# Expert weights of a mixture-of-experts stage laid on SBUF partitions in neighbouring rows, with the other operands read at a step

## Chip, cores and metric

The kernel runs on one core of a Trainium2 chip. The metric is device time in microseconds (us); before the change the median of three runs is 3232.88 us (3232.8 to 3234.47).

## What is computed

One layer of a hybrid encoder for 384 tokens (256 of a new stream, 8 running streams of 16) with 2,048 channels, all in fp32: a projection that feeds two recurrent branches, their merge, a mixture of experts, and a gated per-layer embedding. The part that matters here is the mixture of experts:

```python
def expert_block(args):
    rows, e = args
    xb = x2[rows]                                        # tokens sent to expert e, 2048 channels
    hdn = jax.nn.silu(xb @ w_gate[e]) * (xb @ w_up[e])   # 512 hidden channels
    return hdn @ w_down[e]
```

There are 32 experts, and each token goes to two. Each expert has three matrices of 4 MB: `w_gate` and `w_up` of 2,048 rows by 512 columns (a row is 2 KB), `w_down` of 512 rows by 2,048 columns (a row is 8 KB). The other stages (`w_in`, `w_out_m`, `w_out_r`, `w_o`, `w_ple_gate`) are dense products.

## The kernel before, in words

One function, `hybrid_stream_step`, writes out one instruction stream per engine; semaphores alone order them. The stages follow each other: input projection and state-space branch (L1129), the second branch (L1199), the merge (L1224), the output projection (L1253), router, experts (L1290 on TensorE), the gated embedding (L1341).

**Expert stage.** The 32 experts are run in 16 pairs; an even expert is x = 0 and an odd one x = 1 of its pair. Every expert has 64 slots for tokens. All 128 slots of a pair are gathered at once by `pick_tokens` (L1291): for each block of 128 channels TensorE multiplies a slice of the normalised tokens (`xtok`, the stationary operand, 128 tokens by 128 channels) by a 0/1 matrix `pick`, summed over three token tiles. That is 16 blocks by 3 tiles, 48 calls, and the profile records two passes for each fp32 call, 96 in all. VectorE scales each result by the gain `g_ffn` on its way into `xe` (L1029). So a partition of `xe` holds a channel, and block k holds channels 128k to 128k + 127.

TensorE then runs for each expert: the gate product and the up product (L1314, 64 passes each), two transposes of the hidden rows (L1322), and the down product (L1332, 32 passes). Between the odd expert's up product and its transposes it runs `pick_tokens` for the next pair (L1318).

**Weights.** There is one buffer for each of gate, up and down, 32 KB in each partition, so each can be loaded again only when its last product is done. SP issues the loads in one order, gate, up, down of an expert after another, and waits ahead of each for the product that frees its buffer:

```python
for i, (dst, name) in enumerate(((w_gate, "w_exp_gate"), (w_up, "w_exp_up"), (w_down, "w_exp_down"))):
    sp.wait_ge(e_step, n * 4 + (1, 2, 4)[i])
    sp.dma_start(dst, a[name][0, ds(e, 1), :, :].rearrange("o (k p) c -> p (o k) c", p=128)).then_inc(ew_loaded[i], 16)
```

Row 128k + p lies on partition p, so a partition's rows lie 128 rows apart in memory. ScalarE evacuates the down product and stores it to HBM on its own DMA queue, two stores of 256 KB for each expert (L692). The first expert's loads are issued some 70 us ahead of its first product.

Of the kernel before, what the change touches and what calls it, by code (L numbers as in the profile page):

```python
# [8 lines left out]
D = 2048  # L9
KC = D // 128  # L10
# [21 lines left out]
FF = D // 4  # L32
# [11 lines left out]
P_GMIX, P_GFFN, P_GPLE, P_GSSM = 0, 16, 32, 48  # L44
# [10 lines left out]
def hybrid_stream_step(nc, a, outs, scr):  # L55
    fp32, i32 = mybir.dt.float32, mybir.dt.int32
    ALU, ACT, AX = mybir.AluOpType, mybir.ActivationFunctionType, mybir.AxisListType
    ds = bass.ds
# [4 lines left out]
    with ctx:  # L63
# [3 lines left out]
        def sem(name):  # L67
            return ctx.enter_context(nc.semaphore(name))
# [129 lines left out]
        ir32 = rr.take(NE)  # L198
        rcol = v3(rr.take(24 * NT), 24)
        rrow = rr.take(16)  # L200
        npass_i = rr.take(2).bitcast(i32)
        ridx = rr.take(2 * NT).bitcast(i32)
        eweight = v3(rr.take(2 * NT), 2)
# [20 lines left out]

        cg = [slot[i][:, h * D:(h + 1) * D] for i in (0, 1, 5) for h in range(2)]

        router_in, r_mm, r_lt, r_exp, r_step = sem("router_in"), sem("r_mm"), sem("r_lt"), sem("r_exp"), sem("r_step")
        rank_mm, pass_ready = sem("rank_mm"), sem("pass_ready")
        pick_ready = sem("pick_ready")
# [74 lines left out]
        def _(sp):  # L304
# [56 lines left out]
            def load_expert(e, n):  # L361

                for i, (dst, name) in enumerate(((w_gate, "w_exp_gate"), (w_up, "w_exp_up"), (w_down, "w_exp_down"))):
                    sp.wait_ge(e_step, n * 4 + (1, 2, 4)[i])
                    sp.dma_start(dst, a[name][0, ds(e, 1), :, :].rearrange("o (k p) c -> p (o k) c", p=128)).then_inc(ew_loaded[i], 16)


            sp.wait_ge(wo_mm, 27)
# [30 lines left out]
        def _(pool):  # L399
# [75 lines left out]
            pool.dma_start(w_r[:, :, EG:36], a["w_router_expert"][0].rearrange("(k p) c -> p k c", p=128)).then_inc(router_in, 16)  # L475
            pool.dma_start(rbias[:, 0:EG], a["b_router_group"][0].partition_broadcast(128)).then_inc(router_in, 16)
            pool.dma_start(rbias[:, EG:36], a["b_router_expert"][0].partition_broadcast(128)).then_inc(router_in, 16)
            pool.iota(ie32, pattern=[[1, NE]], base=0, channel_multiplier=0, allow_small_or_imprecise_dtypes=True).then_inc(consts_ready, 1)
            pool.iota(ir32, pattern=[[-1, NE]], base=100, channel_multiplier=0, allow_small_or_imprecise_dtypes=True).then_inc(consts_ready, 1)

# [239 lines left out]
        def _(dve):  # L720
# [279 lines left out]

            n_pass = dve.value_load(npass_i[0:1, 0:1], min_val=1, max_val=PASSES)
            dve.sem_inc(xe_evac, 2)
            mlink = Chain(dve, mch)
            with dve.Fori(0, n_pass) as p:
                mlink.loop(p, 13)

                for k in range(2):
                    expert, rank = R(12 + 2 * k), R(13 + 2 * k)
                    mlink(TS(R(17), rank, float(SLOTS), None, ALU.is_lt))
                    mlink(STT(R(17), rank, 0.0, R(17), ALU.is_ge, ALU.mult))  # L1010
                    mlink(TT(R(18), expert, rank, ALU.add))
                    mlink(TT(R(18), R(18), R(17), ALU.mult))
                    V.tensor_copy(ridx[:, k * NT:(k + 1) * NT], R(18))
                    mlink(TT(pweight[:, k, :], eweight[:, k, :], R(17), ALU.mult))
                    mlink(TS(rank, rank, float(SLOTS), None, ALU.subtract))

                def next_pick(q):

                    for t in range(NT):
                        last = TT(pick[:, t, :].rearrange("p (e s) -> p e s", s=SLOTS),  # L1020
                                  spread(rankm[:, t, ds(q * 2, 2)] if not isinstance(q, int) else rankm[:, t, 2 * q:2 * q + 2], SLOTS),
                                  spread_mid(iota64, 2), ALU.is_equal)
                    last.then_inc(pick_ready, 1)

                def next_tokens(n):

                    for b in range(4):
                        dve.wait_ge(xe_tr, n * 4 + b + 2)
                        TT(xe[:, 4 * b:4 * b + 4, :], v3(banks[4 + b % 2][:, :], 4),  # L1029
                           spread(pcol[:, P_GFFN + 4 * b:P_GFFN + 4 * b + 4], 128), ALU.mult).then_inc(xe_evac, 1)  # L1030

                next_pick(0)
                next_tokens(p * (PAIRS + 1))
                with dve.Fori(0, PAIRS) as q:

                    next_pick((q + 1) % PAIRS)
                    for x in range(2):
                        E = p * NE + 2 * q + x
                        dve.wait_ge(e_step, 4 * E + 4 + 2)
                        dve.wait_ge(gu_act, E + 2)  # L1040
                        TT(hrow[x], hrow[x], banks[2 * x + 1][:, 0:FF // 2], ALU.mult).then_inc(h_mul, 1)  # L1041
                        if x == 1:
                            next_tokens(p * (PAIRS + 1) + q + 1)
                        dve.wait_ge(h_tr, E + 1)
                        dve.wait_ge(e_step, 4 * E + 4)
                        V.tensor_copy(hid[x], v3(banks[2 * x + 1][:, FF // 2:FF], FC)).then_inc(gu_done, 1)  # L1046

                dve.wait_ge(pick_ready, p * (PAIRS + 1) + PAIRS + 1)
                mlink(TS(rankm, rankm, float(SLOTS), None, ALU.subtract))
                for n in range(2 * NT):  # L1050
                    k, t = n % 2, n // 2
                    dve.wait_ge(comb_in[n], p * 16 + 16)
                    STT(x_res[:, t, :], cg[n], pweight[:, k, t:t + 1], x_res[:, t, :], ALU.mult, ALU.add).then_inc(comb_done, 1)
                    dve.wait_ge(comb_done, p * (2 * NT) + 2 * NT + n + 2)
                mlink.end(1, 13)
# [22 lines left out]
        def _(pe):  # L1078
# [211 lines left out]
            with pe.Fori(0, n_pass) as p:  # L1290
                def pick_tokens(n):  # L1291

                    pe.wait_ge(pick_ready, n + 1)
                    for b in range(4):
                        pe.wait_ge(xe_evac, n * 4 + b + 1)
                        for q4 in range(4):
                            for t in range(NT):
                                last = mm(banks[4 + b % 2][:, q4 * 128:(q4 + 1) * 128], xtok[t][:, (4 * b + q4) * 128:(4 * b + q4 + 1) * 128],  # L1298
                                          pick[:, t, :], start=(t == 0), stop=(t == NT - 1))
                        last.then_inc(xe_tr, 1)  # L1300

                pick_tokens(p * (PAIRS + 1))
                with pe.Fori(0, PAIRS) as q:
                    for x in range(2):
                        E = p * NE + 2 * q + x

                        pe.wait_ge(xe_evac, (p * (PAIRS + 1) + q) * 4 + 4 + 2)
                        pe.wait_ge(gu_done, E + 1)

                        for i, w in enumerate((v3(arena[:, 0:2 * SLABF], KC), v3(arena[:, 2 * SLABF:4 * SLABF], KC))):  # L1310
                            pe.wait_ge(ew_loaded[i], 16 * E + 16)
                            for k in range(KC):
                                for h in range(2):
                                    last = mm(banks[2 * x + i][h * SLOTS:(h + 1) * SLOTS, 0:FF // 2], xe[:, k, x * SLOTS:(x + 1) * SLOTS],  # L1314
                                              w[:, k, h * (FF // 2):(h + 1) * (FF // 2)], start=(k == 0), stop=(k == KC - 1))
                            last.then_inc(e_step, 1)
                        if x == 1:
                            pick_tokens(p * (PAIRS + 1) + q + 1)  # L1318

                        pe.wait_ge(h_mul, E + 1)  # L1320
                        for c in range(2):
                            last = tr(banks[2 * x + 1][:, FF // 2 + c * 128:FF // 2 + (c + 1) * 128], hrow[x][:, c * 128:(c + 1) * 128], ident)  # L1322
                        last.then_inc(h_tr, 1)
                        pe.wait_ge(gu_done, E + 2)
                        pe.wait_ge(ew_loaded[2], 16 * E + 16)
                        wd = v3(arena[:, 4 * SLABF:6 * SLABF], FC)
                        for j in range(2):
                            pe.wait_ge(dn_free, 2 * E + j + 1)
                            for n in range(FC):
                                f = (n % 2) * 2 + n // 2  # L1330
                                for h in range(2):
                                    last = mm(banks[6 + j][h * SLOTS:(h + 1) * SLOTS, :], hid[x][:, n, :],  # L1332
                                              wd[:, f, (2 * j + h) * 512:(2 * j + h + 1) * 512], start=(n == 0), stop=(n == FC - 1))
                            last.then_inc(e_step, 1)
# [50 lines left out]
```

## Time and profile before

| | us |
|---|---|
| median of three runs | 3232.88 |
| span of the profiled execution, first to last instruction (the only time recorded for it) | 3231.3 |
| TensorE busy with products (90% of the span) | 2907.9 |
| VectorE, ScalarE, GpSimd busy | 585.5, 345.4, 51.0 |
| mean granted TensorE clock | 0.955 of 2.4 GHz |

The span is that of one profiled execution; 1.6 us lie between it and the median. Busy shares are means over stages that have different limits, so each stage has to be read by itself. A granted clock of 1.00 is 2.4 GHz; the lower level is 1.2 GHz, and a share between the two is a stretch that had both.

### The profile page before, as it was taken

What the parts mean: (1) busy time and instruction counts of PE and PEld (TensorE: products, weight loads), DVE (VectorE), ACT (ScalarE), POOL (GpSimd) and SP (SyncE); (2) the same over time, 40 slices, a digit from 0 to 9 for tenths busy, and PEclk for the clock granted to TensorE, in tenths of its full rate; (3) what the DMA queues carried; (4) which work ended last, traced back from release to release, by engine and by line L of the source; (5) the groups of instructions that cost most, each with busy time, mean ns of one, the idle gap of its engine ahead of it and who ended that gap; (6) DMA issues with size and microseconds to landing.
All of it is one profiled execution on the core that took longest, in us unless ns stands there. A gap on an engine that the chain in (4) does not pass through costs nothing.

```text
span 3231.3 us, 34069 instructions
## 1 busy us (share of the span) xinstructions
PE 2907.9 (90%) x14086; PEld 1892.7 (59%) x14086; DVE 585.5 (18%) x1118; ACT 345.4 (11%) x573; POOL 51.0 (2%) x76
## 2 busy tenths in 40 slices
PE   3989899999999999999999968888888888887697
PEld 2556565555555555555558865555545554554586
DVE  3243424224433000000000030000000000010311
ACT  2121121212222000000000010000000000000101
POOL 1000000000000000000000000000000000000000
PEclk8999999999999999999999969999999999999799
DMA  6252443322323333333333249999999999998422
GB/s 140 84 163 70 144 133 107 114 91 84 110 84 104 104 104 100 96 95 98 103 131 119 69 153 391 401 392 399 400 399 400 397 397 398 402 397 311 149 78 91
DMA packets 359592, 646.61 MB, mean 200 GB/s; under 512 B 7789, under 2 KB 196709, under 8 KB 340261
## 3 DMA queue, kind: packets, MB, share of 16 engines
q1 hardware_dynamic: 340944, 600.06, 52.0%
q0 software_dynamic: 6528, 27.54, 3.1%
q10 hardware_dynamic: 12090, 18.62, 1.6%
q8 instruction: 19, 0.31, 0.0%
q14 instruction: 11, 0.08, 0.0%
HBM read 616.16 MB, written 30.04 MB: 200 GB/s over the span
## 4 chain that ended last, share of the span: by engine, by line
PE 79%; DMA 14%; DVE 4%; issue 1%; ACT 1%; ACTq 0%; DVEq 0%; POOL 0%; POOLq 0%; SPq 0%
PE bank L1236 20%; PE bank L1135 13%; DMA arena<-in_w_exp_up_dram 12%; PE bank L1314 11%; PE bank L1206 8%; PE bank L1298 6%; PE bank L1348 5%; PE bank L1259 5%; PE bank L1332 4%; PE bank L1100 1%; DVE arena L886 1%; PE bank L1190 1%; DMA arena<-in_conv_r_w_dram 1%; PE bank L1350 1%; DMA arena<-in_state_ssm_dram 1%
## 5 line engine op out<-in xcount | busy, mean ns | idle before, releaser
L1236 PE MATMUL bank<-arena 128*128 128x384 f32 x2048 | 660.6, 486 | 0.0
L1314 PE MATMUL bank<-arena 128*64 128x256 f32 x4096 | 489.8, 402 | 109.6 <-DMA arena<-in_w_exp_up_dram 67.5
L1236 PEld LDWEIGHTS bank<-arena 128*128 128x128 f32 x2048 | 389.1, 190 | 271.4
L1314 PEld LDWEIGHTS bank<-arena 128*64 128x64 f32 x4096 | 313.2, 145 | 296.3 <-DMA arena<-in_w_exp_up_dram 74.7
L1135 PE MATMUL bank<-arena 128*128 128x384 f32 x1280 | 416.3, 488 | 0.0
L1135 PEld LDWEIGHTS bank<-arena 128*128 128x128 f32 x1280 | 243.9, 191 | 170.0 <-issue 3.3
L1206 PE MATMUL bank<-arena 128*128 128x384 f32 x1024 | 331.7, 486 | 3.0 <-ACT arena L570 3.0
L1206 PEld LDWEIGHTS bank<-arena 128*128 128x128 f32 x1024 | 194.3, 190 | 140.0 <-ACT arena L570 4.9
L1332 PE MATMUL bank<-arena 128*64 128x512 f32 x1024 | 230.1, 602 | 28.7 <-DVE arena L1046 25.1
L1298 PE MATMUL bank<-arena 128*128 128x128 f32 x1632 | 189.2, 278 | 9.2 <-DVE arena L1020 9.2
L1298 PEld LDWEIGHTS bank<-arena 128*128 128x128 f32 x1632 | 186.0, 194 | 15.5 <-issue 15.5
L1348 PE MATMUL bank<-arena 128*128 128x256 f32 x768 | 172.0, 383 | 1.1 <-DVE arena L745 1.1
L1259 PE MATMUL bank<-arena 128*128 128x256 f32 x768 | 167.7, 382 | 3.4 <-DMA arena<-in_w_o_dram 3.4
L1332 PEld LDWEIGHTS bank<-arena 128*64 128x64 f32 x1024 | 73.9, 138 | 164.4 <-issue 164.4
L1041 DVE TENSOR_TENSOR arena<-arena,bank 128x256 f32<-128x256 f32 x32 | 13.5, 421 | 819.9 <-PE bank L1314 819.9
L1259 PEld LDWEIGHTS bank<-arena 128*128 128x128 f32 x768 | 147.0, 191 | 24.0 <-issue 3.6
L1348 PEld LDWEIGHTS bank<-arena 128*128 128x128 f32 x768 | 147.4, 192 | 21.9 <-issue 1.5
L689 ACT ACTIVATE arena<-bank 128x512 f32<-128x512 f32 x64 | 38.2, 597 | 719.0 <-PE bank L1332 719.0
L1100 PE MATMUL bank<-arena 128*128 128x128 f32 x144 | 31.2, 406 | 53.5 <-DVE arena L742 53.5
L1029 DVE TENSOR_TENSOR arena<-bank,arena 128x512 f32<-128x512 f32 x68 | 47.1, 692 | 144.6 <-PE bank L1298 144.6
L922 DVE TENSOR_TENSOR arena<-arena,bank 128x384 f32<-128x384 f32 x16 | 8.9, 554 | 310.8 <-PE bank L1236 310.8
L1100 PEld LDWEIGHTS bank<-arena 128*128 128x128 f32 x144 | 27.9, 217 | 57.4 <-DVE arena L742 57.4
(287 smaller groups left out, 1350.5 us busy)
## 6 DMA issues: line engine op xcount, KB each, us to landing
arena<-in_w_exp_gate_dram SPq DMA_DIRECT2D x32, 4096.0 KB, 20.1
arena<-in_w_exp_up_dram SPq DMA_DIRECT2D x32, 4096.0 KB, 23.3
arena<-in_w_exp_down_dram SPq DMA_DIRECT2D x32, 4096.0 KB, 22.8
arena<-in_w_in_dram SPq DMA_DIRECT2D x48, 2048.0 KB, 8.3
arena<-in_w_out_m_dram SPq DMA_DIRECT2D x8, 2048.0 KB, 8.1
arena<-in_w_out_r_dram SPq DMA_DIRECT2D x8, 2048.0 KB, 8.1
arena<-in_w_o_dram SPq DMA_DIRECT2D x8, 2048.0 KB, 8.2
expert_rows<-arena ACTq DMA_DIRECT2D x64, 256.0 KB, 6.9
```

The source lines that it names most:

```text
L689: A(yrow[:, j, :], banks[6 + j][:, :], ACT.Copy).then_inc(dn_free, 1)
L886: link(V.reciprocal(la_, la_))
L1029: TT(xe[:, 4 * b:4 * b + 4, :], v3(banks[4 + b % 2][:, :], 4), spread(pcol[:, P_GFFN + 4 * b:P_GFFN + 4 * b + 4], 128), ALU.mult).then_inc ...
L1100: last = tr(banks[b][:, 128 * q:128 * q + 128], staging(n)[:, (4 * b + q) * 128:(4 * b + q + 1) * 128], ident)
L1135: last = mm(banks[(m + c) % 2][:, 0:T], w[:, k, c * 128:(c + 1) * 128], xnT[:, k, :], start=(k == 0), stop=(k == KC - 1))
L1206: last = mm(banks[m % 2][:, 0:T], slab[s % 2][:, k, c * 128:(c + 1) * 128], xnT[:, k, :], start=(k == 0), stop=(k == KC - 1))
L1236: last = mm(banks[2 * s + cc][:, 0:T], slab[s % 2][:, k, cc * 128:(cc + 1) * 128], rhs[:, k, :], start=(k == 0), stop=(k == KC - 1))
L1259: last = mm(banks[3 * s + t][:, 0:SLAB], mixed[:, k, t * 128:(t + 1) * 128], slab[s][:, k, :], start=(k == 0), stop=(k == KC - 1))
L1298: last = mm(banks[4 + b % 2][:, q4 * 128:(q4 + 1) * 128], xtok[t][:, (4 * b + q4) * 128:(4 * b + q4 + 1) * 128], pick[:, t, :], start=(t = ...
L1314: last = mm(banks[2 * x + i][h * SLOTS:(h + 1) * SLOTS, 0:FF // 2], xe[:, k, x * SLOTS:(x + 1) * SLOTS], w[:, k, h * (FF // 2):(h + 1) * ( ...
L1332: last = mm(banks[6 + j][h * SLOTS:(h + 1) * SLOTS, :], hid[x][:, n, :], wd[:, f, (2 * j + h) * 512:(2 * j + h + 1) * 512], start=(n == 0) ...
L1348: mm(bank[:, 0:SLAB], xn2T[:, k, t * 128:(t + 1) * 128], slab[s][:, k, :], start=(k == 0), stop=(k == KC - 1))
```

## The change

Gate and up: partition p now gets rows 16p to 16p + 15, which lie next to each other, 32 KB in one run. Down: partition p gets rows 2p and 2p + 1 of each half of the 512, two runs of 16 KB. The contraction of a product runs over partitions and blocks, so what meets the weights has to be laid out alike: block k of `xe` now holds channels k, 16 + k, 32 + k, ..., and `pick_tokens` takes its stationary slice of `xtok` with a step of 16 elements (64 bytes); the transposes of the hidden rows take theirs with a step of 2 (8 bytes). The gain comes in the same order from a new tile `gffn_p`, loaded by GpSimd's queue after the router's parameters; VectorE waits for it once, before the expert stage.

```diff
@@ tiles
+        gffn_p = rr.take(KC)
+        gffn_in = sem("gffn_in")
@@ load_expert (SP)
-                    sp.dma_start(dst, a[name][0, ds(e, 1), :, :].rearrange("o (k p) c -> p (o k) c", p=128)).then_inc(ew_loaded[i], 16)
+                    w = a[name][0, ds(e, 1), :, :]
+                    if i < 2:
+                        w = w.rearrange("o (p k) c -> p (o k) c", p=128)
+                    else:
+                        w = w.rearrange("o (h p c) d -> p (o h) c d", h=2, p=128)
+                        dst = dst.rearrange("p (h c) d -> p h c d", h=2)
+                    sp.dma_start(dst, w).then_inc(ew_loaded[i], 16)
@@ GpSimd, after L477
+            pool.dma_start(gffn_p, a["g_ffn"][0].rearrange("(p k) -> p k", k=KC)).then_inc(gffn_in, 16)
@@ VectorE, after L1002
+            dve.wait_ge(gffn_in, 16)
@@ next_tokens (VectorE, L1029)
-                           spread(pcol[:, P_GFFN + 4 * b:P_GFFN + 4 * b + 4], 128), ALU.mult).then_inc(xe_evac, 1)
+                           spread(gffn_p[:, 4 * b:4 * b + 4], 128), ALU.mult).then_inc(xe_evac, 1)
@@ pick_tokens (TensorE, L1298)
-                                last = mm(banks[4 + b % 2][:, q4 * 128:(q4 + 1) * 128], xtok[t][:, (4 * b + q4) * 128:(4 * b + q4 + 1) * 128],
+                                last = mm(banks[4 + b % 2][:, q4 * 128:(q4 + 1) * 128], xtok[t][:, 4 * b + q4:D:KC],
@@ transposes of the hidden rows (TensorE, L1322)
-                            last = tr(banks[2 * x + 1][:, FF // 2 + c * 128:FF // 2 + (c + 1) * 128], hrow[x][:, c * 128:(c + 1) * 128], ident)
+                            last = tr(banks[2 * x + 1][:, FF // 2 + c * 128:FF // 2 + (c + 1) * 128], hrow[x][:, c:FF // 2:2], ident)
```

## Rows read from the trace of the kernel before

**Rows 1.** The page: rate in 40 slices of the span, and the chain's shares.

```profile
GB/s 140 84 163 70 144 133 107 114 91 84 110 84 104 104 104 100 96 95 98 103 131 119 69 153 391 401 392 399 400 399 400 397 397 398 402 397 311 149 78 91
...
PE 79%; DMA 14%; DVE 4%; issue 1%; ACT 1%; ACTq 0%; DVEq 0%; POOL 0%; POOLq 0%; SPq 0%
PE bank L1236 20%; PE bank L1135 13%; DMA arena<-in_w_exp_up_dram 12%; PE bank L1314 11%; PE bank L1206 8%; PE bank L1298 6%; PE bank L1348 5%; PE bank L1259 5%; PE bank L1332 4%; PE bank L1100 1%; DVE arena L886 1%; PE bank L1190 1%; DMA arena<-in_conv_r_w_dram 1%; PE bank L1350 1%; DMA arena<-in_state_ssm_dram 1%
```

**Rows 2.** Windows: the merge, the expert stage, and one pair of experts.

```profile
core 0: us, PE busy (x) PEld busy (x) DVE busy (x) ACT busy (x) POOL busy (x), PEclk, DMA share, GB/s
...
1017.00:1678.00 661.00, 661.00 (x2054) 389.42 (x2053) 60.96 (x84) 34.20 (x48) 0.00 (x0) 1.00 0.31 96
...
1929.00:2978.70 1049.70, 901.72 (x6720) 565.75 (x6720) 80.28 (x178) 70.44 (x111) 0.00 (x0) 0.95 1.02 390
...
2190.65:2255.93 65.28, 55.50 (x423) 35.07 (x420) 4.97 (x11) 4.44 (x7) 0.00 (x0) 0.97 1.04 400
```

**Rows 3.** Chain that ended last, over one pair: start us, us, what.

```profile
2227.92 8.81 PE bank L1314 x64
2236.73 10.93 PE bank L1298 x96
...
2248.84 7.09 PE bank L1332 x32
2255.93 13.83 PE bank L1314 x128
...
2269.78 23.68 DMA arena<-in_w_exp_up_dram
```

**Rows 4.** Timeline of SP's queue over that pair: start us, us, DMA issued.

```profile
2213.32 5.54 SPq L365 DMA_DIRECT2D arena<-in_w_exp_down_dram  x1
...
2236.77 2.51 SPq L365 DMA_DIRECT2D arena<-in_w_exp_up_dram  x1
2255.96 0.37 SPq L365 DMA_DIRECT2D arena<-in_w_exp_down_dram  x1
```

**Rows 5.** DMA view: 2228.2 to 2236.7 (down), 2238.5 to 2247.5 (gate), 79 to 83.

```profile
DMA packets 452, 3.58 MB, mean 421 GB/s; under 512 B 8, under 2 KB 8, under 8 KB 18
...
DMA packets 1710, 3.49 MB, mean 387 GB/s; under 512 B 8, under 2 KB 8, under 8 KB 1710
...
DMA packets 124, 1.38 MB, mean 346 GB/s; under 512 B 0, under 2 KB 0, under 8 KB 17
...
q1 hardware_dynamic: 107, 1.31, 93.8%
```

**Rows 6.** Timeline, first loads after the queue stood empty, and the product behind them.

```profile
1937.42 0.41 SPq L365 DMA_DIRECT2D arena<-in_w_exp_gate_dram  x1
1944.12 0.38 SPq L365 DMA_DIRECT2D arena<-in_w_exp_up_dram  x1
...
1964.46 8.81 PE L1314 MATMUL bank<-arena 128*64 128x256 f32 x64 [4.65 <-DMA arena<-in_w_exp_up_dram]
```

**Rows 7.** Line 1298 (duration ns min/median/max), and its first gather in the chain.

```profile
L1298 PEld LDWEIGHTS bank<-arena x1632: 186/192/333, 1915.5 to 2970.6; 128*128 128x128 f32 x182
L1298 PE MATMUL bank<-arena x1632: 274/275/577, 1915.5 to 2970.7; 128*128 128x128 f32 x182
...
1915.54 13.47 PE bank L1298 x96
```

**Rows 8.** Small VectorE operations by line: duration ns min/median/max, elements.

```profile
L947 DVE TENSOR_TENSOR arena<-arena x1: 171/171/171, 1896.9 to 1896.9; 128x12 f32<-128x12 f32 x1
...
L991 DVE TENSOR_TENSOR arena<-arena x2: 257/258/259, 1908.2 to 1909.5; 128x96 f32<-128x96 f32 x2
...
L894 DVE TENSOR_TENSOR arena<-arena x4: 211/212/214, 767.2 to 1038.6; 128x32 f32<-128x32 f32 x4
```

**Rows 9.** GpSimd's queue at the router's loads, and the page on ScalarE's stores.

```profile
1691.22 0.55 POOL L477 DMA_DIRECT2D arena<-in_b_router_expert_dram  x1
...
expert_rows<-arena ACTq DMA_DIRECT2D x64, 256.0 KB, 6.9
```

## The prediction, made before the changed kernel ran

> **What bounds the kernel now.** I read the page's slices first. Most of the span moves some 100 GB/s; twelve slices stand at 391 to 402 GB/s, and 12% of the chain is waits for `w_exp_up` [rows 1]. So there are two kinds of stage, and the windows show them: in the merge TensorE is busy all the time and the DMA engines 0.31; in the expert stage the DMA share is 1.02 and TensorE is busy 901.72 of 1049.70 us [rows 2]. Only the expert stage loads what the change touches, so all of the effect must lie there.
>
> One pair of experts takes 65.28 us [rows 2]. The chain over it shows how it closes [rows 3]: the odd expert's up weights land, its up product takes 8.81 us, the gather for the next pair 10.93, the down product 7.09, then the next even expert's gate and up products 13.83, and then TensorE waits for the next odd up weights, 23.68 us after their issue. The wait is for a queue that never empties. After the odd up weights come the odd down, the even gate and the even up weights; the next even down load is issued at 2255.96, right when the odd down product frees its buffer [rows 4], while the even up load, issued at 2236.77, is still under way: by the rates of the next part it ends near 2259.5. So the queue has some 3.5 us to spare there, and nowhere less. Two limits lie close together: the bytes (65.3 us) and a loop through TensorE that contains the gather.
>
> **The transfers.** Two stretches that hold one kind of load: 452 packets for 3.58 MB (8 KB, down) at 421 GB/s, 1,710 for 3.49 MB (2 KB, gate) at 387 [rows 5]. A matrix of 4.194 MB so takes 9.96 and 10.84 us; four of the one and two of the other are 63.3, and the four stores of a pair take the other 2.0, 0.5 each. Over 16 engines a 2 KB packet costs 84.7 ns and an 8 KB packet 311.3, thus 36.9 ns per KB and 10.9 fixed. Carried on, 16 KB and 32 KB runs give 436 and 440 GB/s, 9.6 and 9.5 us. No load of the trace has such runs; the longest are 12.2 KB (107 packets, 1.31 MB), in a stretch with other queues at 346 GB/s [rows 5], 12.1 us for 4 MB, but that load reads the same 12 KB for every partition. So the ends are 9.5 and 12.1; I take 9.7 for all six, next to the single-load rows, with 9.96 as the likely upper end. By bytes alone a pair drops to 65.28 − 4 × 1.14 − 2 × 0.26 = 60.2 us.
>
> That the runs do merge is likely: the 12.2 KB packets come from eight neighbouring rows of 1.5 KB that the load names separately.
>
> **The gather.** This is what pays. 96 passes in 10.93 us are 113.9 ns apart, and each loads 128 columns of `xtok`; a load is recorded at 192 ns and overlaps the product before it [rows 3, 7]. Now the columns lie 64 bytes apart. No TensorE read in the trace steps so. The ends: no cost (113.9 ns), and the price of a step elsewhere. VectorE has such operands: line 894 reads and writes 32 elements 64 bytes apart and takes 212 ns; lines 947 and 991, whose elements lie together, take 171 for 12 and 258 for 96, 1.04 ns per element, which makes 192 for 32 [rows 8]. The step costs 20 ns over 32 elements, 1.67 ns for each instead of 1.04. If a stepped element costs 1.67 ns on TensorE's port too, 128 columns take 214 ns, the loads set the pace, and a gather takes 96 × 214 = 20.5 us. If only the ratio 1.6 carries over, it takes 17.6.
>
> The Trainium skill ("SBUF — State Buffer", section "Door 1: The DMA port swizzle") says that SBUF is read in lines of 16 bytes, that full bandwidth needs at least two hits on a line, and that every new line is paid for. That speaks against the step of 64 bytes, one hit per line, and not against the transposes' step of 8. Rows 8 agree in sign; no row shows it for TensorE. What a new line costs it does not say; with a second access for every column (an estimate) a gather would be 21.9 us and the sum some 24 us above mine, and without the rule the sum would be that of the first rival.
>
> I take 20.5 us, because the measured rows with this very step show a price and no row shows its absence. It lies on TensorE's path in the loop.
>
> **The loop after.** From odd up landing to odd up landing: up product 7.1 (13.83 for two in a row [rows 3], and 0.2 for a first load that nothing hides; the longer 8.81 followed a wait of 4.65 us [rows 6], and with transfers of 9.7 behind a 7.1 us gate product the wait is 2.6), gather 20.5, transposes and copies 1.2 (from the end of the gather to 2248.84 [rows 3]), down product 7.1: 35.9 us. Only then is the even down load issued, behind it the odd gate and up loads: 3 × 9.7 = 29.1, and two stores, 1.0. By now the queue is empty: three loads were there from the odd up landing on, 29.1 us, and 35.9 have passed. A restart costs more than bytes: the first loads after an empty queue were issued at 1937.42 and both were in at 1964.46, 27.0 us for 21.7 of bytes and 1.0 of stores, 4.3 over [rows 6]. I take 3.0, since part of that may belong to short packets; the ends are 2 and 4.3. The loop is 69.0 us against 65.3.
>
> **The sum.** 15 loops at +3.7 are +55.5. The first two loads of the stage are 2.3 faster. The last pair's stretch after its up weights grows by 9.6 − 1.7 = 7.9. The first gather, 13.47 us with nothing beside it [rows 7], grows by 9.6. Together +70.7, on the span of 3231.3 with the 1.6 that lies around it to the median: 3304 us. Restarts of 2 and 4.3 with transfers of 9.7 and 9.96 make 3289 to 3334.
>
> **At nothing:** the load of `gffn_p` (one more DMA on GpSimd's queue, 0.55 us of issue like its neighbour's [rows 9]; its first reader is VectorE's gain behind the first gather, which starts at 1915.54 [rows 7], over 220 us later, so VectorE's wait finds it done and holds nothing up; the output projection hides the 0.55 us, which is what it costs without that cover); the gain itself, the same instruction on another tile; the transposes, two loads per expert at a step of 8 bytes that no row prices; at the full price found above for 64 bytes (0.1 us a load) they would be +6 us over 32 experts, at no price nothing. SP's issues of 2.51 and 5.54 us [rows 4] should shrink to 0.4 with fewer packets; SP has only waits behind them. ScalarE's stores (6.9 us to landing [rows 9]) will stand behind packets of 1.2 us and land later; their next reader comes an expert later, over 20 us, and the cover goes only if they take three times as long. If the loop is longer, the next thing late is the odd gate load.
>
> **Rivals.**
> 1. *The step is free on TensorE.* For: a weight load's time is hidden behind products in most lines. Against: rows 8. Then the gather stays at 10.93, the loop is 26.3 + 29.1 + 1.0 + up to 4.3, at most 60.7, the bytes 60.2, so 60.4: −4.9 × 15 − 2.3 − 1.7 = −77, 3156; with 9.96 for the transfers 3177. I put it at 3165. The decision point between this and the forecast: the sum moves 17 us for each us of a gather, so it is zero at 16.3 us, 170 ns a load. (The skill's "TensorE: Matmul & The Clock Gate", section "LDWEIGHTS (loading the stationary operand)", makes a weight load a matter of its column count alone, which would be this rival; no row shows a load with a step.)
> 2. *Only the ratio carries over*, 17.6 us: the loop is 66.1, +0.8 × 15 + 9 = +21, 3254.
> 3. *Long runs are slow or don't merge.* At 346 GB/s the bytes of a pair are 74.6 and the sum +150 or more, 3385; unmerged runs with the slow gather give a loop of 71.4, near 3345. For: the 12.2 KB row. Against: its source is one place for all partitions.
>
> **Chances.** Forecast 0.48, rival 1 0.33, rival 2 with all between 0.15, rival 3 0.04. Within 0.2% (6.5 us, about what a measurement here can tell) falls only part of rival 2: 0.03. Faster is rival 1 and the shorter gathers of rival 2: 0.38. Slower is the rest: 0.59. The range must hold both signs: from 3160, inside rival 1's stretch, to 3325, leaving out rival 3 and the ends. The likeliest case alone has 3289 to 3334.
>
> **What would show it.** Line 1298: a weight load near 300 ns and a gather near 20 us on the chain (right), or 192 and 11 (rival 1). The expert stage: packets of 16 and 32 KB, a rate above 421 GB/s within a transfer, but a mean below 400 and a DMA share below 1, with the even down load issued after the even up load landed. The prediction is wrong if the gather keeps its length, or if the rate within transfers doesn't rise.

## The result, and the profile of the changed kernel

The changed kernel takes 3333.35 us (median of 4 runs, 3328.64 to 3340.15) against 3232.84 before: 1.031 times as long, 95% interval 1.030 to 1.033. Slower was forecast, by 71 us; it is 100, and the time lies 8 us above the range. Times here and below are medians of fast runs: one run of the step with short runs (5387.6 us) and one of the step in half of the calls (6197.3 us) were in a slow state and are left out. The profiled span went from 3231.3 to 3331.5 us, and both executions stand 1.5 to 1.9 us below their medians.

The page of the changed kernel, the lines that answer to [rows 1]:

```profile
GB/s 141 77 158 104 129 128 105 98 102 81 107 105 78 101 101 101 101 101 101 101 155 101 151 259 326 376 375 373 376 377 318 373 375 374 379 372 264 149 85 88
...
PE 81%; DMA 12%; DVE 4%; issue 1%; ACT 1%; ACTq 0%; DVEq 0%; POOL 0%; POOLq 0%; SPq 0%
PE bank L1246 20%; PE bank L1145 12%; PE bank L1324 11%; PE bank L1308 11%; DMA arena<-in_w_exp_up_dram 9%; PE bank L1216 8%; PE bank L1269 5%; PE bank L1358 5%; PE bank L1342 3%; DVE arena L895 1%; PE bank L1110 1%; PE bank L1200 1%; DMA arena<-in_conv_r_w_dram 1%; PE bank L1360 1%; DMA arena<-in_state_ssm_dram 1%
```

Line numbers grew by nine or ten: the gather is now L1308, the gate and up products L1324, the down product L1342. The gather's share of the chain went from 6% to 11%, the wait for the up weights from 12% to 9%, and the plateau of the rate from 400 to 375 GB/s. Each load is faster, as shown below, and the stage as a whole still moves less.

Windows of the changed kernel: the stage, one pair, and the wait and the product behind it (columns as in [rows 2]):

```profile
core 0: us, PE busy (x) PEld busy (x) DVE busy (x) ACT busy (x) POOL busy (x), PEclk, DMA share, GB/s
...
1938.30:3081.00 1142.70, 1050.48 (x6718) 726.86 (x6720) 80.27 (x178) 70.46 (x111) 0.00 (x0) 0.98 0.85 358
...
2040.30:2112.03 71.73, 65.81 (x420) 45.44 (x420) 4.97 (x11) 4.44 (x7) 0.00 (x0) 0.98 0.86 366
...
2109.08:2112.03 2.95, 0.00 (x0) 0.00 (x0) 0.00 (x0) 0.38 (x1) 0.00 (x0) 1.00 0.87 371
2112.03:2120.85 8.82, 8.82 (x65) 5.35 (x65) 0.00 (x0) 0.00 (x0) 0.00 (x0) 0.81 1.01 429
...
2051.00:2069.50 18.50, 18.50 (x87) 18.50 (x86) 2.08 (x3) 0.00 (x0) 0.00 (x0) 1.00 0.98 425
2071.00:2079.50 8.50, 8.05 (x44) 3.23 (x46) 0.92 (x4) 1.19 (x2) 0.00 (x0) 1.00 0.00 0
```

A pair took 65.28 us with the DMA engines always busy and now takes 71.73 at a share of 0.86. The last line shows where the rest went: for 8.5 us nothing moves at all.

The chain that ended last, over that pair (start us, us, what):

```profile
2040.28 8.81 PE bank L1324 x64
2049.10 21.18 PE bank L1308 x96
...
2071.45 7.09 PE bank L1342 x32
2078.53 13.83 PE bank L1324 x128
2092.39 19.61 DMA arena<-in_w_exp_up_dram
```

and SP's queue at its beginning:

```profile
2029.55 0.38 SPq L373 DMA_DIRECT2D arena<-in_w_exp_down_dram  x1
2037.56 0.34 SPq L373 DMA_DIRECT2D arena<-in_w_exp_gate_dram  x1
2049.14 0.33 SPq L373 DMA_DIRECT2D arena<-in_w_exp_up_dram  x1
```

These three, issued by 2049.14, land by 2070.2, and the next load can only be issued when the odd down product ends, at 2078.5. Against [rows 3] the gather is 10.25 us longer; against [rows 4] an issue takes 0.33 to 0.38 us where two took 2.51 and 5.54.

The loads themselves did what they should. The DMA view of 2050.9 to 2059, one gate load, beside [rows 5]:

```profile
DMA packets 112, 3.67 MB, mean 453 GB/s; under 512 B 0, under 2 KB 0, under 8 KB 0
```

112 packets for 3.67 MB are 32 KB each, so the runs did merge. (The mean of so few packets is coarse; over 18.5 us the window above has 425 GB/s with two loads and the gap between landings in it. In the trace's landing times an even up matrix follows its gate matrix in 9.71 us, where it was 10.82: 432 GB/s.)

The gather's line, beside [rows 7]:

```profile
L1308 PEld LDWEIGHTS bank<-arena x1632: 291/311/315, 1917.0 to 3073.1; 128*128 128x128 f32 x182
L1308 PE MATMUL bank<-arena x1632: 351/381/578, 1917.0 to 3073.2; 128*128 128x128 f32 x182
```

A weight load went from 192 to 311 ns, and 96 passes from 10.93 to 21.18 us: 220.6 ns a pass instead of 113.9.

### The profile page after: what moved, and what is told of

The parts are those of the page before. It is cut to its first block, busy times and chain, and to the rows that moved or that the text cites. A ratio compares the mean times of both kernels' runs of the same rounds, so it can differ in the third digit from the quotient of the medians.

```text
span 3331.5 us, 34070 instructions
## 1 busy us (share of the span) xinstructions
PE 3063.1 (92%) x14086; PEld 2058.9 (62%) x14086; DVE 585.5 (18%) x1118; ACT 345.4 (10%) x573; POOL 51.4 (2%) x77
## 4 chain that ended last, share of the span: by engine, by line
PE 81%; DMA 12%; DVE 4%; issue 1%; ACT 1%; ACTq 0%; DVEq 0%; POOL 0%; POOLq 0%; SPq 0%
PE bank L1246 20%; PE bank L1145 12%; PE bank L1324 11%; PE bank L1308 11%; DMA arena<-in_w_exp_up_dram 9%; PE bank L1216 8%; PE bank L1269 5%; PE bank L1358 5%; PE bank L1342 3%; DVE arena L895 1%; PE bank L1110 1%; PE bank L1200 1%; DMA arena<-in_conv_r_w_dram 1%; PE bank L1360 1%; DMA arena<-in_state_ssm_dram 1%
## 5 line engine op out<-in xcount | busy, mean ns | idle before, releaser
L1246 PEld LDWEIGHTS bank<-arena 128*128 128x128 f32 x2048 | 389.1, 190 | 271.4
L1324 PE MATMUL bank<-arena 128*64 128x256 f32 x4096 | 477.2, 395 | 56.2 <-DMA arena<-in_w_exp_up_dram 45.7
L1324 PEld LDWEIGHTS bank<-arena 128*64 128x64 f32 x4096 | 308.6, 142 | 235.0 <-DMA arena<-in_w_exp_up_dram 53.0
L1308 PE MATMUL bank<-arena 128*128 128x128 f32 x1632 | 360.8, 383 | 9.2 <-DVE arena L1030 9.2
L1308 PEld LDWEIGHTS bank<-arena 128*128 128x128 f32 x1632 | 357.6, 312 | 15.5 <-issue 15.5
L1145 PEld LDWEIGHTS bank<-arena 128*128 128x128 f32 x1280 | 243.9, 191 | 170.0 <-issue 3.3
L1216 PEld LDWEIGHTS bank<-arena 128*128 128x128 f32 x1024 | 194.6, 190 | 140.6 <-ACT arena L579 4.9
L1342 PE MATMUL bank<-arena 128*64 128x512 f32 x1024 | 226.8, 595 | 26.4 <-DVE arena L1056 26.4
L1342 PEld LDWEIGHTS bank<-arena 128*64 128x64 f32 x1024 | 73.1, 137 | 158.0 <-issue 158.0
L1269 PEld LDWEIGHTS bank<-arena 128*128 128x128 f32 x768 | 147.9, 193 | 24.2 <-issue 3.6
L1358 PEld LDWEIGHTS bank<-arena 128*128 128x128 f32 x768 | 145.8, 190 | 21.1 <-issue 1.3
L1110 PE MATMUL bank<-arena 128*128 128x128 f32 x144 | 31.1, 406 | 54.2 <-DVE arena L751 54.2
L1110 PEld LDWEIGHTS bank<-arena 128*128 128x128 f32 x144 | 28.0, 217 | 58.2 <-DVE arena L751 58.2
## 6 DMA issues: line engine op xcount, KB each, us to landing
arena<-in_w_exp_gate_dram SPq DMA_DIRECT2D x32, 4096.0 KB, 16.3
expert_rows<-arena ACTq DMA_DIRECT2D x64, 256.0 KB, 12.5
```

Source lines behind the costliest of these rows:

```text
L1110: last = tr(banks[b][:, 128 * q:128 * q + 128], staging(n)[:, (4 * b + q) * 128:(4 * b + q + 1) * 128], ident)
L1145: last = mm(banks[(m + c) % 2][:, 0:T], w[:, k, c * 128:(c + 1) * 128], xnT[:, k, :], start=(k == 0), stop=(k == KC - 1))
L1216: last = mm(banks[m % 2][:, 0:T], slab[s % 2][:, k, c * 128:(c + 1) * 128], xnT[:, k, :], start=(k == 0), stop=(k == KC - 1))
L1246: last = mm(banks[2 * s + cc][:, 0:T], slab[s % 2][:, k, cc * 128:(cc + 1) * 128], rhs[:, k, :], start=(k == 0), stop=(k == KC - 1))
L1269: last = mm(banks[3 * s + t][:, 0:SLAB], mixed[:, k, t * 128:(t + 1) * 128], slab[s][:, k, :], start=(k == 0), stop=(k == KC - 1))
L1358: mm(bank[:, 0:SLAB], xn2T[:, k, t * 128:(t + 1) * 128], slab[s][:, k, :], start=(k == 0), stop=(k == KC - 1))
```

## The experiments

The length of a pair below is the mean over 15, from one landing of odd up weights to the next, in the trace's landing times, for one profiled execution of each kernel. The last column is the ratio to runs of the kernel before taken along with it (medians 3230.9 to 3233.9 us).

| kernel | gather us | pair us | time us | against before |
|---|---|---|---|---|
| before | 10.93 | 65.77 | 3232.8 | |
| changed | 21.18 | 71.56 | 3333.4 | 1.031 (1.030 to 1.033) |
| long runs, no step | 10.93 | 62.31 | 3167.6 | 0.979 (0.977 to 0.981) |
| step, short runs | 21.17 | 75.27 | 3389.7 | 1.048 (1.045 to 1.050) |
| step in half the calls | 16.05 | 64.84 | 3226.6 | 0.998 (0.997 to 0.9995) |
| step of 2, 4, 8 | 11.52, 22.66, 23.07 | 62.32, 72.20, 72.54 | 3177, 3347, 3355 | one run each |
| changed, clock kept up | 21.17 | 70.16 | 3313.4 | 1.025 (1.023 to 1.027) |
| tokens reordered once | 10.93 | 61.77 | 3176.5 | 0.982 (0.980 to 0.984) |
| reordered, clock kept up | 10.93 | 62.21 | 3176.3 | 0.982 (0.980 to 0.985) |
| reordered, gather later | 10.93 | 61.79 | 3164.2 | 0.978 (0.976 to 0.980) |

**Long runs without the step.**

```diff
-  xtok[t][:, 4 * b + q4:D:KC],
+  xtok[t][:, (4 * b + q4) * 128:(4 * b + q4 + 1) * 128],
```

> The changed kernel with the gather's slices taken in neighbouring columns again (step 1); the long runs of the loads, the gain and the transposes stay as changed. The gathered channels then don't meet the weights' rows, so the expert stage computes other numbers with the same instructions. Theory (the stepped weight loads of the gather set the pace, and the loads themselves became faster): a gather is back at 10.9 us, a matrix stays at 9.7 us, a pair takes 60.2 us by bytes, at most 61.4 by the loop (8.8 + 10.9 + 1.2 + 7.1 and the 33.4 from the even down load's issue to the odd up landing); 3145 to 3165 us in all. Rival (the long runs are at fault: the stage's mean rate fell from 390 to 358 GB/s and the stores wait behind packets of 1.2 us): a pair stays near 71 us, above 3300.

3167.6 us. The rival is out by over 130 us; the theory's upper end was passed by 2.5, and a pair, at 62.31 us, is above the 61.4 that was its most. The chain of this kernel:

```profile
2146.85 8.81 PE bank L1324 x64
2155.66 10.93 PE bank L1308 x96
...
2167.76 7.09 PE bank L1342 x32
2174.85 13.83 PE bank L1324 x128
...
2188.70 20.62 DMA arena<-in_w_exp_up_dram
```

The gather is back at 10.93, and the other products of this stretch have the lengths they had. So the long runs with no step to pay for are worth 66 us.

**The step with short runs.** The same line of the kernel before, changed the other way round.

> The kernel before with the step of 16 elements in the gather alone; loads, gain and transposes as before. The gathered channels don't meet the weights' rows, so the expert stage computes other numbers with the same instructions. Theory: a gather of 21.2 us, the loop is 38.3 plus two transfers of 10.84 and one of 9.96, stores 1.0 and a restart of 3.3 to 4.3, so 74.2 to 75.2 us a pair; 15 loops, the first gather and the last stretch make +144 to +159, 3377 to 3392 us. Rival (long runs at fault): the loads hide the longer gather, a pair stays near 65.8 us and only the first gather's 8 us show, 3240 to 3250.

3389.7 us, within the theory's stretch, and a pair of 75.27, at its upper end. The step alone costs 156 us; 156 − 66 is 90, near the 100 of both together. The two edits don't add exactly, since the bytes bound a pair in some of these kernels and the loop in others.

**The step in half of the calls.**

```diff
-  xtok[t][:, 4 * b + q4:D:KC],
+  xtok[t][:, 4 * b + q4:D:KC] if b < 2 else xtok[t][:, (4 * b + q4) * 128:(4 * b + q4 + 1) * 128],
```

> The changed kernel with the step in 24 of the gather's 48 calls (the first two of four banks) and neighbouring columns in the others; the expert stage computes other numbers with the same instructions. Theory: a gather of 16.0 us, a loop of 8.8 + 16.0 + 1.2 + 7.1 + 33.4 = 66.6 us, +12 over 15 loops, -3.5 for the first loads, +7.5 for the first gather and the last stretch: 3243 to 3255 us, near no change. Rival (the step breaks the order of loads and products as such, whatever its length): near 3290 or the changed kernel's 3333.

3226.6 us. The gather is 16.05 us as worked out, halfway, and the time is close to no change (the prediction's decision point was a gather of 16.3 us), so the cost is one of length and not of order. It lies 16 us below the theory's stretch, and the chain says why:

```profile
2093.92 7.13 PE bank L1324 x64
2101.05 16.05 PE bank L1308 x96
```

The odd up product takes 7.13 us here, not the 8.81 that the expectation had taken over from the changed kernel. With 7.13 the loop is 64.9 us; 64.84 was measured.

**The granted clock.** In the changed kernel the 2.95 us ahead of that product have a granted clock of 1.00 and the product itself 0.81, which is part of it at 1.2 GHz (windows above). In the kernel with half of the step a wait of the same length leaves it at 1.00; the wait and the product in one pair of that kernel:

```profile
2090.90:2093.92 3.02, 0.07 (x2) 0.00 (x0) 0.00 (x0) 0.38 (x1) 0.00 (x0) 1.00 0.84 355
2093.92:2101.05 7.13, 7.13 (x65) 4.58 (x65) 0.00 (x0) 0.00 (x0) 0.00 (x0) 1.00 1.01 429
```

The waits are 2.89 to 3.02 us in the changed kernel and 2.89 to 3.00 us here, in 15 pairs each; behind them the product took 8.81 us every time in the one and 7.13 every time in the other. So in the changed kernel the wait was filled with products that nothing reads:

```diff
+  if x == 1 and i == 1:
+      for _ in range(11):
+          mm(banks[3][:, FF // 2:FF // 2 + 128], ident, ident, start=True, stop=True)
   pe.wait_ge(ew_loaded[i], 16 * E + 16)
```

> The changed kernel with 11 products of the identity by itself (128 columns, two passes each, 2.5 us, into a part of a bank that is free) between the odd expert's gate and up products, where TensorE waits 2.97 us. Theory (the up product takes 8.81 us instead of 7.13 because the granted clock drops after the wait): the clock stays at 1.00, the up product is 7.13, a pair 69.9 us instead of 71.6, 15 x 1.7 + 1.7 = 27 us less, 3300 to 3312. Rival (the product is long because loads land in the same memory meanwhile, or because its first weight loads stand in a queue): it stays at 8.81, and the time at 3333.

3313.4 us, 20 below the changed kernel and just above the theory's 3312, with the product at 7.13 in the timeline:

```profile
2182.51 2.72 PE L1323 MATMUL bank<-arena 128*128 128x128 f32 x22
2185.50 7.13 PE L1327 MATMUL bank<-arena 128*64 128x256 f32 x64 [0.27 <-DMA arena<-in_w_exp_up_dram]
```

The product is at 7.13 us in all 16 pairs: the clock was the cause of the longer product. A pair lost 1.40 of the 1.7 us on the mean.

**Other steps.** The gather's slices with steps of 2, 4 and 8 elements:

```diff
-  xtok[t][:, 4 * b + q4:D:KC],
+  xtok[t][:, (4 * b + q4) // s * 128 * s + (4 * b + q4) % s:(4 * b + q4) // s * 128 * s + 128 * s:s],
```

> The changed kernel with a step of 2 elements (8 bytes) in the gather; the expert stage computes other numbers with the same instructions. Theory (two elements of one 16-byte line in a row are read at full rate, as the Trainium skill's page says): a pass stays at 113.9 ns, a gather at 10.9 us, 3160 to 3175 us in all. Rival (any step costs: the transposes, at this step, have weight loads of 205 ns instead of 142): a pass of 150 ns or more, a gather of 14.5 us or more, above 3190.

> The changed kernel with a step of 4 elements (16 bytes) in the gather; the expert stage computes other numbers with the same instructions. Theory (one element of each line): as with the step of 16, 220.6 ns a pass, 21.2 us a gather, 3325 to 3340 us. Rival (the cost grows with the step): between step 2 and step 16, 13 to 18 us a gather, 3190 to 3290.

> The changed kernel with a step of 8 elements (32 bytes) in the gather; the expert stage computes other numbers with the same instructions. Theory: as with the step of 16, 21.2 us a gather, 3325 to 3340 us. Rival (the cost grows with the step): 16 to 20 us a gather, 3240 to 3315.

The gather's weight loads with a step of 2 elements (duration ns min/median/max):

```profile
L1308 PEld LDWEIGHTS bank<-arena x1632: 193/196/331, 1914.8 to 2915.0; 128*128 128x128 f32 x182
```

With a step of 4:

```profile
L1308 PEld LDWEIGHTS bank<-arena x1632: 307/330/332, 1917.0 to 3085.4; 128*128 128x128 f32 x182
```

With a step of 8:

```profile
L1308 PEld LDWEIGHTS bank<-arena x1632: 312/335/339, 1915.8 to 3091.6; 128*128 128x128 f32 x182
```

196, 330, 335 and, at 16, 311 ns: nearly nothing at 8 bytes, the whole price at 16, and no growth beyond it. The rivals, a price for any step and one that grows, are both out; the step of 2 costs 0.6 us a gather, not the 3.6 its rival needed. These are single runs, but the gathers differ by 10 us. All three times missed their stretch upwards, by 2, 7 and 15 us; the gathers of steps 4 and 8, at 22.66 and 23.07 us, are longer than the 21.2 expected.

**The step paid once.** The change can keep its long runs if the tokens are put into the new order where VectorE scales them:

```diff
-  TS(staging(n), src, rstd, None, ALU.mult)
+  TS(staging(n).rearrange("p (k q) -> p k q", k=KC), src.rearrange("p (q k) -> p k q", k=KC), rstd, None, ALU.mult)
```

with the gain, the router's weights and its products in that order too, and the gather in neighbouring columns.

> The changed kernel, but the step is paid once: VectorE writes the normalised tokens in the order of the new layout (it reads with the step, three tiles), the router's weights and the gain follow that order, and the gather takes neighbouring columns. Theory: the expert stage is as with the loads alone, 60.2 to 61.4 us a pair, and the three scalings of 128 x 2048, 1.29 us each, take 3.4 us each at 1.67 ns per element, +6 us on the path; 3150 to 3172 us. Rival: as with the loads alone, above 3300; or the price moves to VectorE in full, with scalings of 10 us and more, 3175 to 3190.

3176.5 us, 57 below the kernel before, though above the theory's upper end by 4.5. VectorE's scaling:

```profile
L752 DVE TENSOR_SCALAR arena<-arena x3: 1948/1982/1990, 1862.6 to 1875.8; 128x2048 f32<-128x2048 f32 x3
```

It takes 1.98 us at a step of 64 bytes, 0.97 ns per element, where it took 1.29 us without a step, 0.63 ns per element. So VectorE does pay for the step, 0.7 us a scaling, but not the 1.67 ns per element that was expected; the three scalings cost 2 us more and not 6. The miss lies in the pairs, 61.77 us each where 61.4 was the most expected.

**Closing the rest of the gap.** Two attempts to bring a pair to 60.2 us, both on the reordered version: the products of the identity as above, and the gather behind the odd down product (VectorE's part, which scales the gather's results, moves back with it).

```diff
-  if x == 1:
-      pick_tokens(p * (PAIRS + 1) + q + 1)
   pe.wait_ge(h_mul, E + 1)
...
       last.then_inc(e_step, 1)
+  if x == 1:
+      pick_tokens(p * (PAIRS + 1) + q + 1)
```

> The version in which VectorE writes the tokens in the new order, with the same 11 products of the identity between the odd expert's gate and up products. Theory: without the drop of the clock (9.99 and 7.13 us take turns in its up product) the loop is 7.1 + 10.9 + 1.2 + 7.1 = 26.3 us against 29.1 of queued loads, so the bytes bound a pair at 60.2 to 60.6 instead of 61.8; 15 to 27 us less, 3150 to 3162. Rival (the pair is bounded by something other than the loop, such as the stores or the odd gate load): 61.8 a pair, 3170 to 3177.

> The version in which VectorE writes the tokens in the new order, with the gather for the next pair moved behind the odd expert's down product, so that it no longer stands between the odd up landing and the next even down load. Theory: the loop without the gather is 18 us against 29.1 of queued loads, the queue never runs empty, a pair takes its bytes, 60.2 to 60.6 us, whatever the clock; 3150 to 3162. Rival (TensorE's own sum, now without the gather hidden in a wait, bounds the pair): 62 us and more, 3170 to 3190.

The first missed: 3176.3 us, no change, though the up product took 7.13 us in all 16 pairs. The time fits its rival, a pair bounded by something other than the loop; a pair took 62.21 us.

The second has 3164.2, the fastest of all and 2 us above its stretch, but not for the reason given: a pair takes 61.79 us and not 60.2 to 60.6. What it gains lies behind the last pair, whose gather no product reads any more. The chain ahead of the last stores in the reordered version:

```profile
2890.91 7.13 PE bank L1327 x64
2898.04 10.93 PE bank L1311 x96
...
2910.15 7.11 PE bank L1345 x32
```

and with the gather later:

```profile
2885.62 17.75 DMA arena<-in_w_exp_down_dram
...
2903.60 8.80 PE bank L1342 x32
```

From the last landing of up weights to the wait for these stores it is 27.9 us in the one and 21.6 in the other, 6.3 less; the two profiled spans differ by 5.6. The medians differ by 12 us: the profiled execution of the reordered version was its fastest of four and the other's its slowest, and the rest of the 12 us can't be placed in a trace.

The stage from 1944 to 2900, in the reordered version and with the gather later:

```profile
1944.00:2900.00 956.00, 851.07 (x6514) 539.50 (x6511) 75.74 (x168) 68.14 (x108) 0.00 (x0) 0.98 1.00 424
...
1944.00:2900.00 956.00, 862.72 (x6504) 542.59 (x6500) 77.17 (x168) 68.18 (x108) 0.00 (x0) 0.97 1.00 424
```

Both have a DMA share of 1.00 and 424 GB/s, so there was hardly an idle stretch of the DMA engines left for a kept clock or a shorter loop to fill. The 26.2 MB of a pair at this rate take 61.8 us; that restates the measured pair and doesn't explain it, and single pairs of these two kernels took 60.8 to 63.8 us. Why the mean is 61.8 and not 60.2 is open.

## Why the prediction was right or wrong

- **The place.** Right. The gather grew, it stands on TensorE's path between the odd up weights and the next even down load, and the queue ran empty behind it. The two halves of the change run alone show the signs: −66 and +156 us.
- **The gather.** 20.5 us forecast, 21.18 measured. The number was near, but the ground for it was not sound: the price per element came from VectorE operations of 32 elements, and at 2,048 elements VectorE takes 0.97 ns for each and not 1.67. That the price holds for TensorE was luck as far as [rows 8] go. What fits the runs is the rule cited from the Trainium skill ("SBUF — State Buffer", section "Door 1: The DMA port swizzle"): two hits on a 16-byte line are enough. The sweep nearly agrees for TensorE's weight loads: 120 ns a pass at two hits against 113.9 for neighbouring columns, and 236, 240 and 220.6 at one. The other rule cited from the Trainium skill, in "TensorE: Matmul & The Clock Gate", section "LDWEIGHTS (loading the stationary operand)", that only the columns count, fails here: 128 columns took 192 or 311 ns.
- **The loads.** 9.7 us forecast for a matrix, 9.71 measured between landings with no stores beside them, 10.0 to 10.6 with stores beside them. The way to it had a slip: 36.9 ns is per 1,000 bytes, and was used per 1,024. In one unit the rows for 2 and 8 KB carry on to 9.8 us for runs of 16 KB and 9.7 for 32 KB, not to 9.6 and 9.5; 9.7 was chosen for the doubt, and came out right.
- **The up product: the step that failed.** The loop took 7.1 us for it and not 8.81, because "the wait is 2.6" and the longer product had followed a wait of 4.65. The wait was 2.89 to 3.02 us, as the up load, with a store beside it, landed 10.1 us behind the gate load and not 9.7; and the granted clock fell all the same, to 0.81 over the product, in 15 of the 16 pairs. (In the first, behind a wait of 1.15 us, it took 7.13.) 15 times 1.7 are 25 us, of which the run with the clock kept up gives back 20. The trace of before already spoke against this step: six of its odd gate products took 8.81 us behind waits of 2.98 to 3.35 us, and an up product behind 3.16 us took 7.13. Two rows of its timeline:

```profile
2083.80 8.81 PE L1314 MATMUL bank<-arena 128*64 128x256 f32 x64 [3.09 <-DMA arena<-in_w_exp_gate_dram]
...
2359.10 7.13 PE L1314 MATMUL bank<-arena 128*64 128x256 f32 x64 [3.16 <-DMA arena<-in_w_exp_up_dram]
```

- **The loop.** 69.0 us forecast, 71.56 measured on the mean: 1.6 from the up product (14 of these 15 pairs have the longer one), 0.7 from the gather, 0.2 from the restart (from the even down load's issue to the odd up landing 33.3 us against 33.1). Working back the other way, the kernel before has a mean of 65.77, and the prediction had taken one pair of 65.28; that takes 7 us off. The last stretch grew by 10.0 and not 7.9, again the up product, which went from 9.11 us to 8.81 there and not to 7.1; the first gather grew by 7.8 and not 9.6.
- **The range.** Its top was set at 3325, below the forecast's own upper end of 3334, and the time is 8 us above it. The up product alone is worth the 25 us worked out above. That 3334 would have held the time is luck: it came from a restart of 4.3 us and transfers of 9.96, and the runs showed 3.2 (33.3 less three transfers and two stores) and 9.71.
- **Edits costed at nothing.** They cost nothing on the path, but one cover was used up. ScalarE's stores now take 12.5 us to land instead of 6.9, behind long packets as forecast: the long runs without the step have 13.4, the step with short runs 6.8. The second store of an odd expert takes 18.5 us on the mean where it took 10.2, and in 15 pairs ScalarE waits for it ahead of the next even expert's first evacuation, which it never did before:

```profile
2099.16 0.60 ACT L698 ACTIVATE arena<-bank 128x512 f32<-128x512 f32 x1 [11.94 <-DMA expert_rows<-arena]
2101.28 0.60 ACT L698 ACTIVATE arena<-bank 128x512 f32<-128x512 f32 x1 [1.52 <-PE bank L1342]
```

  The second evacuation still waits for TensorE, so TensorE lost nothing by it. The last stores, with no loads beside them, still take 3.1 on the chain.
- **Rival 1** (the step is free) would have had 3156 to 3177; the kernel with long runs and no step, which is that case, has 3168.

## What to carry to other kernels

A longer run in a DMA is worth what the rate gains only while the queue stays full; look for the wait that lets the next load be issued, and keep new work off that path. When a layout makes another operand stepped, look at what that operand is: a stationary operand of fp32 at a step of 16 bytes or more nearly doubled the time of a pass here (113.9 to 220.6 ns and more), at 8 bytes it did not (120), and the same step on VectorE, three times in all and not 17 times 96, cost 2 us. A stall of some 3 us ahead of a product can go on costing after it has ended, through the granted clock (1.7 us in 15 pairs here), so take the price of a stall from every row of the trace that has one of its length, and not from the longest.

## What the runs showed of the hardware that was not expected

- A step of 64 bytes costs TensorE's weight loads 119 ns over 128 columns and VectorE 0.7 us over 2,048 elements (1.98 us instead of 1.29), 0.34 ns each. The 20 ns over 32 elements that small VectorE operations at this step showed are more for each; they also write at the step, which the scaling doesn't. The cause was not looked for.
- Steps of 4 and 8 elements are slightly dearer than 16 (236 and 240 against 220.6 ns a pass). Why is open.
- The transposes' weight loads, at a step of 8 bytes, went from 142 to 205 ns, while the gather's at that step grew by 4. They stand on the path, but from the end of the gather to the down product it is 1.15 us in the changed kernel and 1.18 before, so no cost shows; the difference was not followed up.
- Waits of 2.89 to 3.02 us ahead of the same product left the granted clock at 0.81 in one kernel and at 1.00 in another. The length of the wait alone does not decide: in the reordered version with the clock kept up a gate product behind a wait of 2.46 us had 0.81, and in the kernel before an up product behind 3.16 us had 1.00. That the clock made the product longer is shown; why it fell where it did is open.
- With the DMA engines at a share of 1.00 a pair takes 61.8 us on the mean where loads of 9.7 and stores of 0.5 make some 60.2. In the version with the gather later the six loads of a pair land 9.6 to 11.0 us apart (medians by kind), with the stores among them. Whether long packets make the stores dearer was not tried.
